# Moving the four value groups of the first sequence one convolution tile later

### What does this kernel compute?

```python
# mixer a: short causal convolution, then a chunked delta rule
qkv_c, new_buf = causal_conv(buf, qkv, conv_w)             # 3 * 1024 columns, silu behind it
k = l2norm(k)
decay = exp(where(incl, G[:, None] - G[None, :], -inf))    # G: cumulative sums of g, per head
a_mat = where(strict, beta * (k @ k.T) * decay, 0)         # then a unit triangular solve

# mixer b for the sampled sequences: paged cache, stick-breaking weights
kp = cache_k[page_table]; vp = cache_v[page_table]         # 16 pages of 128 rows each
a  = sb_weights(q @ kp.T * SCALE + bias)
o_b = a @ vp
```

### What was edited?

One table is changed. Quads 0 to 3 stand behind conv tiles 4, 6, 8 and 10 on PE. As SP reads the same table, the loads of quads 1, 2 and 3 move from its steps 4, 6 and 8 to steps 5, 7 and 9. The load of quad 0 stays in step 0. Nothing is added or removed.

```diff
-CONV_QUADS = {3: 0, 5: 1, 7: 2, 9: 3}
+CONV_QUADS = {4: 0, 6: 1, 8: 2, 10: 3}
```

### What did one profiled run look like?

One profiled execution on the slowest core, in us unless ns is written; L12 is line 12 of the kernel. 1 busy time (PEld: TensorE's weight loads), 2 busy tenths in 40 slices (PEclk: granted clock), 3 DMA queues, 4 the chain that ended last, 5 costly groups with the idle time before them and its releaser, 6 DMA issues.

```text
span 1366.6 us, 27707 instructions
## 1 busy us (share of the span) xinstructions
PE 1313.4 (96%) x10479; PEld 1206.3 (88%) x10479; DVE 800.1 (59%) x2973; ACT 520.0 (38%) x788; POOL 183.9 (13%) x261
## 2 busy tenths in 40 slices
PE   6999999999989989999999999999999999999998
PEld 5999986687789877878988788999999999999998
DVE  5689759967889958787564323356544444432222
ACT  4333357635864532334334332234422222222222
POOL 2000001100630162400310000001111111110000
PEclk9999999999999989999999999999999999999999
DMA  8559969759733299989789986423333333332232
GB/s 305 179 169 330 314 211 313 250 173 351 236 107 92 63 322 314 366 301 330 213 244 335 373 283 200 140 79 92 93 93 93 94 93 93 93 90 85 89 98 75
DMA packets 256859, 265.56 MB, mean 194 GB/s; under 512 B 22987, under 2 KB 215677, under 8 KB 255927
## 3 DMA queue, kind: packets, MB, share of 16 engines
q1 hardware_dynamic: 256295, 262.75, 59.3%
q10 hardware_dynamic: 432, 1.06, 0.2%
HBM read 244.26 MB, written 19.70 MB: 193 GB/s over the span
## 4 chain that ended last, share of the span: by engine, by line
PE 74%; DVE 8%; SPq 4%; DMA 4%; ACT 4%; issue 2%; POOL 2%; POOLq 0%; ACTq 0%; DVEq 0%
PE ps L1178 56%; PE ps L1218 4%; PE ps L1299 3%; DVE kring L2426 1%; PE ps L1310 1%; PE ps L1284 1%; SPq L781 1%; SPq L847 1%; DVE wring_split L646 1%; DMA wring<-in_w_in 1%; POOL R L3087 1%; DVE R L2545 1%; PE ps L1484 1%; DVE vring L2548 1%; PE ps L1520 1%
## 5 line engine op out<-in xcount | busy, mean ns | idle before, releaser
L1178 PE MATMUL ps<-obT_split,wring_split 128*128 128x268 f32 (+2 forms) x1296 | 264.4, 285 | 0.0
L1178 PE MATMUL ps<-obT_split,qv_split 128*128 128x260 f32 (+2 forms) x1024 | 215.7, 292 | 4.6 <-DVE wring_split L646 2.5
L646 DVE TENSOR_TENSOR wring_split<-wring,vring_split 128x1024 fp32r<-128x1024 f32 (+1 forms) x92 | 118.1, 1284 | 150.1 <-ACT vring_split L640 150.1
L1178 PEld LDWEIGHTS ps<-obT_split,wring_split 128*128 128x128 f32 (+1 forms) x1296 | 201.9, 189 | 0.5
L1178 PE MATMUL ps<-obT_split,vring_split 128*128 128x260 f32 (+1 forms) x960 | 195.7, 285 | 0.7 <-issue 0.7
L1178 PE MATMUL ps<-xn_split,vring_split 128*128 128x260 f32 (+1 forms) x960 | 193.2, 282 | 0.0
L1178 PE MATMUL ps<-xn_split,qv_split 128*128 128x260 f32 (+2 forms) x896 | 183.9, 287 | 0.0
L1178 PEld LDWEIGHTS ps<-obT_split,qv_split 128*128 128x128 f32 (+1 forms) x1024 | 159.3, 190 | 23.2 <-issue 18.9
L1178 PEld LDWEIGHTS ps<-obT_split,vring_split 128*128 128x128 f32 x960 | 147.6, 188 | 3.2 <-issue 2.9
L1178 PEld LDWEIGHTS ps<-xn_split,vring_split 128*128 128x128 f32 x960 | 148.0, 188 | 0.1
L640 ACT ACTIVATE vring_split<-wring 128x1024 fp32r<-128x1024 f32 (+1 forms) x92 | 95.0, 1034 | 130.0 <-DMA wring<-in_w_ffn_out 84.3
(11 more groups left out here) (429 smaller groups left out, 2087.3 us busy)
## 6 DMA issues: line engine op xcount, KB each, us to landing
wring<-in_w_in SPq DMA_DIRECT2D x72, 512.0 KB, 6.7
kring<-in_cache_k SPq DMA_DIRECT2D x64, 512.0 KB, 5.3
wring<-in_w_ffn_in SPq DMA_DIRECT2D x44, 512.0 KB, 3.8
vring<-in_cache_v SPq DMA_DIRECT2D x32, 512.0 KB, 5.5
kring<-in_cache_v SPq DMA_DIRECT2D x32, 512.0 KB, 5.7
vring<-in_cache_k SPq DMA_DIRECT2D x24, 512.0 KB, 5.6
R<-in_cache_k SPq DMA_DIRECT2D x24, 512.0 KB, 6.8
obT<-in_cache_v SPq DMA_DIRECT2D x24, 512.0 KB, 5.8
```

Of the source, the lines that this page charges most:

```text
L646: nc.vector.tensor_tensor(fr(w_part(wlo[:, p % RING, :], p)), w_part(wring[:, p % RING, :], p), w_part(w_high(p), p), ALU.subtract).then_i ...
L1178: last = mm(ps[0:m, tile_bank(t) + i, 0:n], fr(w), fr(x[k][:, a + i * n:a + i * n + n]), start=(k == 0 and w is w_h and x is hi), stop=(k ...
```

### How fast was the old version?

| what | value |
|---|---|
| median of 3 runs | 1369.18 us (1366.68 to 1371.39) |
| the profiled execution | 1368.55 us, of which span 1366.6 us |
| PE busy | 96% of the span |
| DVE, ACT, POOL busy | 59%, 38%, 13% |
| convolution stage | about 289 to 478 us from the start of the span |
| chunk stage of the delta rule | about 495 to 640 us |

### What happened to the run time?

The edit cost 0.78% of the run time.

The changed kernel takes 1378.1 us (median of 6 runs, 1374.59 to 1379.97), the kernel before 1367.76 us in the same series (6 runs, 1363.67 to 1371.39). The ratio is 1.0078, with a 95% interval from 1.0056 to 1.0099: slower. The profiled execution took 1376.93 us, of which span 1374.8 us, so it is 8.4 us above the profiled execution of before, while the medians lie 10.3 apart.

What follows compares the result with a forecast made beforehand. PE is nearly always busy, but the chain ending last runs from tile 9's weights through decay rows, POOL and ACT. Terms 2.5 + 4.4 + 1.7 - 2.8 = 5.8 on 1368.55 gave 1374.3 us, range 1370 to 1380.

Steps and rivals of the forecast that it cites:

- The step called certain: SP's step 7: quad 2's four loads take 4.40 us of the queue ahead of the decay rows, without cover.
- the decay rows' chain: Waits from the decay rows' landing through POOL, ACT and POOL to PE's key products; a late landing delays them all.
- the bigger delay: Rival, chance 0.26: POOL's masks find the same neighbours and gain nothing, +8.6 us, or 1377.2.
- Quad 1: On PE: pages issued until 329.27, landing at 336.5, so its wait grows from 2.94 to about 7.3 us.
- faster: Rival, chance 0.08: PE's whole stall at quad 1 goes, 5.9 us, giving 1362.6.
- Tile 9's weights: SP's step 5: issued 4.40 us later, landing at 338.9, so ACT's split and SP's step 7 are 2.5 late.
- The rows: Last decay rows' flight behind quad 2's loads: 7.5 us, or +1.7, so that POOL starts at 358.1.
- The masks: POOL's masks 0 and 1 with a copy take 7.2 us instead of 9.95, as DVE's convolutions are nearly over: gain 2.8.
- the smaller of the two sums: The total with POOL's mask gain taken off: 8.6 - 2.8 = 5.8 us.
- the sum's end at ACT, with PE kept as a floor only: POOL and ACT's delay of 5.8 us decides the convolution stage; PE alone makes it only 3.0 longer.
- the slow clock charged once: PE's half-speed clock was counted only behind quad 1's wait, as before.
- to pass a delay through to the end in full: A delay at 395 us reaches the kernel's end in full, through the inversion and PE's later stages.

Runs made afterwards that it cites:

- e2: Changed kernel with decay rows 2 to 4 issued ahead of quad 2's loads in SP's step 7; ratio to before 1.0099.
- e1: Changed kernel with the loads of quads 1 to 3 back in SP's steps 4, 6 and 8, PE's new order kept; ratio to before 0.9993.
- e3: Changed kernel with sixteen filler matmuls of 128 columns added on PE ahead of key norm 6; ratio to before 1.009.
- e13: Changed kernel with filler matmuls on PE at two waits, 16 ahead of key norm 6 and 14 ahead of the products of keys; ratio to before 1.0085.
- e7: Changed kernel with quad 1's loads alone back in SP's step 4; ratio to before 1.003.
- e12: Changed kernel with all quad loads in their old steps and decay rows 2 to 4 behind quad 2's loads in SP's step 6; ratio to before 1.0008.
- e4: Kernel before with all five blocks of decay rows issued in SP's step 3; ratio to before 1.0046.
- e16: Changed kernel with loads in old steps and PE fillers ahead of key norm 6, the products of keys and the last chunk's outputs; ratio to before 0.9975.
- e9: Kernel before with SP's part of the change alone, loads of quads 1 to 3 in steps 5, 7 and 9; ratio to before 1.0192.

### Why was the prediction right, and where it was off?

**Sign, place and mechanism were right.** The step called certain, quad 2's loads ahead of the decay rows, is in SP's timeline, and the runs with one half of the change each show that SP's order is the whole cause. That the time follows the decay rows' chain is read from the chain of waits; it is not shown by taking the rows out of it, since in e2 quad 2's stall on PE took their place. One of the steps from there to the end failed, as told below.

**The number.** By the profiled executions, against which the sum was made, the change cost 8.4 us, by the medians 10.3, and not 5.8. The measured 1376.93 lies next to the 1377.2 of *the bigger delay*, but by chance: that rival had POOL's masks take as long as before, and they took 7.68 us and not 9.95.

**Quad 1.** Forecast: no earlier than two pages issued at 322.82, a wait of about 7.3. Measured: pages at 322.67, a wait of 6.44, behind it the half clock. The *faster* rival needed the loads begun by 317.5; they began at 325.48. Its other half failed too: in e1 quad 1 does not wait, and the 5.9 us do not reach the end.

**Tile 9's weights.** Forecast landing 338.9; ACT's split began at 339.04, directly from that transfer in the chain. Here two errors cancel: the load went out 1.1 us sooner than 4.40 behind 327.04, and took 8.72 to land where I took 7.5. The key page of step 7 was forecast for 343.7 and went at 343.79.

**The rows.** Forecast flight 7.5, measured 8.06; POOL forecast at 358.1, measured 357.63. The last row load was to go out 6.9 us later than before and went out 5.89 later, as the row loads took SP less time than before; the longer flight ate half of that. The stage itself started 0.59 earlier, so in its own time POOL is 8.74 late, against 8.6 forecast.

**The masks.** From 357.63 to `unit_keys` at 365.31 they took 7.68, not 9.95, a gain of 2.3 where I took 2.8. DVE did its convolutions before POOL began, in 4.66 us and not 7.33. The trace agrees with the rule on shared ports in the Trainium skill, page "SBUF — State Buffer", section "SBUF: two separate sides", which I had used for the smaller of the two sums.

**The step that failed** is the sum's end at ACT, with PE kept as a floor only and the slow clock charged once, at quad 1; the second slow stretch, ahead of tile 12, stood in the sum at nothing. I had PE at norm 6 at 379.3; it was there at 382.21 - 3.88 = 378.3, and ACT let it go at 382.21, 5.88 later than before, as the sum of 5.8 says. But the wait had grown from 2.42 to 3.88, and behind it PE ran at 1.2 GHz: the norms took 3.75 (before 1.96), `sum_v(0)` 3.41 (1.84), tile 12 7.88 (5.94), 5.3 us in all. So ACT could read tile 12 only at 397.79, 9.83 later than before and not 5.9: 3.9 us that the sum did not have. (The rest was covered, as ACT before came to the finished tile 12 only after other work of its own.) Some 1.4 came back at once, since the products took 3.84, where before 5.4 lie between POOL's end at 395.17 and tile 14 at 400.57: tile 14 is 8.45 late, the span 8.2. With this stall alone filled (e3), and the products at the same slow clock as before (5.47, 5.36), tile 14 is 117.50 - 111.70 = 5.8 late, which is the forecast. So the missed term is worth 3.2 us at tile 14, or 2.4 if one takes off the 0.9 by which POOL was earlier in e3.

**The second weak step** was to pass a delay through to the end in full. It did hold for the change itself (9.0 at tile 14, 8.8 at the FFN). It did not hold for the fillers: 3.8 us gained at tile 14 were 0.6 at the FFN. So I can't say that 1378.1 would have been 1374 without the missed term.

### What carries over to other kernels?

A table that places both a computation and its loads is two changes in one: read it first as a change of the loading engine's queue, and ask for each load what stands behind it there. More time between load and use can help only if the load keeps its place; here it went back by a step as well, behind pages that could not go sooner. And even where it kept its place (e1), a wait taken away on the busiest engine did not shorten the whole, as another chain ran beside it. When a chain moves to another engine by a few microseconds, ask whether the engine that now waits will run at the slower clock behind its wait: here a wait of 3.88 us was followed by 5.3 us lost over the next 15.5, to the end of tile 12.

### What I had not expected of the hardware

A gap of a little over 2 us can be followed by the half clock: behind the wait of 2.23 us in the chunk stage the granted clock was 0.50 from 616 to 624 us in the kernel with two fillers (e13). But the length of the gap does not decide it alone: ahead of key norm 6 the waits of 2.42 (before), 2.98 (e7) and 2.99 (e12) were followed by a clock of 1.00 and norms of 1.95 to 1.96. The Trainium skill, page "TensorE: Matmul & The Clock Gate", part "The HAM clock gate", calls the slow clock the resting state that activity lifts. The rows agree: nobody reads what the fillers compute, but with them the norms, tile 12 and the products ran at 1.00 (e13, 372 to 404 us).

In three kernels (e3, e4 and e16) a copy on VectorE in the inversion's tail took 2.7 us beside POOL's memsets, where it takes 1.04 to 1.08 in the others, and the split behind it 2.29 where it takes 1.22 to 1.24. In these three the memsets begin within the copy, in the others behind it. They are also the three whose chunk stage starts latest behind tile 14: 97.57 to 99.74 us, where it is 93.86 to 95.62 in the others (e9, whose stages lie differently, left aside). So part of what e3 and e4 lost behind tile 14 may be lost here; that was not tried. From e3:

```profile
471.38 2.73 DVE L2563 COPY vring<-vring 128x1024 f32<-128x1024 f32 x1
474.04 2.29 DVE L646 TENSOR_TENSOR wring_split<-wring,qv_split 128x1024 fp32r<-128x1024 f32 x1
```
